# Modulation sums in another form, rotary key columns in two passes, another order in the first FFN products

### What does this kernel compute?

```python
mod = jax.nn.silu(c) @ w_ada + b_ada                  # c: one vector per stream; w_ada 1024 x 6144
sh1, sc1, g1, sh2, sc2, g2 = jnp.split(mod[:, None, :], 6, axis=-1)
h = rms_norm(x, norm_mix_g) * (1 + sc1) + sh1
proj = h @ w_in                                       # c_q 768, c_kv 256, k_r 32, u 512, g_b 512, g_c 512
c_q, c_kv, k_r, u, g_b, g_c = jnp.split(proj, [i1, i2, i3, i4, i5], axis=-1)
latent = rms_norm(c_kv, kv_norm_g)
k_rope_new = apply_rope(k_r[:, :, None, :], pos)[:, :, 0, :]
# attention over latent and k_rope_new; y_conv = g_b * (3-tap convolution of g_c * u)
x = x + g1 * (jnp.concatenate([attn, y_conv], axis=-1) @ w_out)
h = rms_norm(x, norm_ffn_g) * (1 + sc2) + sh2
x = x + g2 * ((jax.nn.silu(h @ w_gate) * (h @ w_up)) @ w_down)
```

### Which lines change?

Three things are changed.

- The modulation sums. ScalarE makes the first step (k = 0) of both streams; VectorE makes the other seven, and then one reduction that transposes 32 x 32 blocks and writes 16 columns of sums for each block of w_ada to `MSUM`. The sums over the four partition groups are gathered by four products with `SEL`: once for blocks 0 to 11 before the last step of the first output product, and once for 12 to 15 after the first c_kv group. GpSimd makes `SEL`. The bias of blocks 12 to 15 is now added after that group, and the loads of the rotary tables and of the c_q slots wait for it.
- The rotary key. The slot holds the high parts of 64 columns beside their low parts, and two passes take it instead of three; ScalarE copies one half of the result, VectorE adds the other.
- The first FFN products. `half_totals` goes ahead of the last step of product 0, `half_spread` ahead of the last step of the first half of product 1, and the first FFN weights are rounded and split at other places.

```diff
@@ TensorE
-            def ada(n, bank, col, dyn=0):
-
-                pe.wait_ge(acc_ready, 2 * dyn + (2 * n + 6))
-                for m in range(2):
-                    for st in range(2):
-                        mm = pe.matmul(PS[:, bank, bass.ds(col + (2 * m + st), 1)],
-                                       ACC[:, n % 2, st, m * P:(m + 1) * P], ONES[:, 0:1], start=True, stop=True)
-                mm.then_inc(ada_used, 1)
+            def gather_sums(bank, first, end):
+
+                pe.wait_ge(acc_summed, end + 2)
+                pe.wait_ge(key_ends_set, 2)
+                for c in range(4):
+                    mm = pe.matmul(PS[:, bank, 0:4 * (end - first)], SEL[:, c, :],
+                                   MSUM[:, first:end, :].rearrange("p n (q c) -> p (n q) c", c=4)[:, :, c],
+                                   start=(c == 0), stop=(c == 3))
+                mm.then_inc(ada_turned, 1)
...
                 product(G_CONV + n, weights_of(n), h, range(KD))
-                for a in used:
-                    ada(a, 7, 24 * i + 4 * a, 6 * i)
...
+            def before_out(k):
+
+                if k == NJ - 1:
+                    gather_sums(7, 0, 12)
+                pe.wait_ge(y_lo, k + 2)
...
-                    ada(n, 6, 8 * i + 4 * n, 2 * i + 12)
-            for n in range(KKV + 1):
+            for n in range(KKV):
                 begin_slot(S_CKV + n)
                 begin_group(G_CKV + n)
                 product(G_CKV + n, weights_of(S_CKV + n), h, range(KD))
+                if n == 0:
+                    gather_sums(6, 12, 16)
+
+            begin_slot(S_KR)
+            begin_group(G_KR)
+            wk = weights_of(S_KR)[0]
+            for k in range(KD):
+                for n in range(NCH):
+                    for x in h:
+                        mm = pe.matmul(PS[:, NCH * (G_KR % 2) + n, 0:CH], wk[k], x[k][:, n * CH:(n + 1) * CH],
+                                       start=(k == 0 and x is h[0]), stop=(k == KD - 1 and x is h[1]))
+            mm.then_inc(ps_full[G_KR % 2], 1)
             total(G_NKV, SSK, 1)
...
-                    if n == 1 and b == 1:
-                        half_spread(1, 3)
                     for k in range(KH):
+                        if (n, b, k) == (0, 1, KH - 1):
+                            half_totals(1, 21)
+                        if (n, b, k) == (1, 0, KH - 1):
+                            half_spread(1, 3)
                         if q == 0:
                             pe.wait_ge(operand_lo, KD * t + KH * b + k + 1)
                         first_step(n, b, k)
-                if n == 0:
-                    half_totals(1, 21)
@@ ScalarE
+            def begin_sums(n, dyn=0):
+
+                act.wait_ge(ada_loaded[n % 2], 8 * dyn + 16 * (n // 2 + 1))
+                act.wait_ge(acc_summed, dyn + (n + 1))
+                for st in range(2):
+                    act.activation(ACC[:, n % 2, st, :], ADA[:, n % 2, 0, :], ACT.Identity, bias=ZERO,
+                                   scale=CS[:, 0, st:st + 1]).then_inc(acc_begun, 1)
...
+                    begin_sums(n + 1, 6 * i)
                     split_hi(n + 2, G_CONV + n, 3 * i, 3 * i)
...
-            act.activation(in_chunks(CQ[0:64, KQ - 1, :]), chunks(G_KR, slice(0, 64)), ACT.Copy)\
-                .then_inc(ps_free[G_KR % 2], 1)
+            act.activation(in_chunks(CQ[0:KRW, KQ - 1, :]), chunks(G_KR, slice(KRW, P)), ACT.Copy)\
+                .then_inc(k_rope_part, 1)
...
-                if m >= 6:
-                    round_first(m - 6)
+                if m in (4, 5):
+                    round_first(m - 4)
...
-            round_first(4)
             act.wait_ge(summed, 21)
             silu_first(0, 0)
+            round_first(4)
@@ VectorE
-                weighted_sum(ACC[:, n % 2], ADA[:, n % 2], 14 * dyn + (14 * n + 14), acc_ready, ks)
+                acc, ada = ACC[:, n % 2], ADA[:, n % 2]
+                for k in ks[1:] if ks[0] == 0 else ks:
...
+                if ks[-1] == KD - 1:
+                    dve.wait_ge(acc_ready, 2 * dyn + (2 * n + 6))
...
+                    dve.tensor_reduce(sums, acc.rearrange("p s (b i) -> p (s b) i", i=32), AX_X, ALU.add,
+                                      apply_transpose=True).then_inc(acc_summed, 1)
...
-            dve.wait_ge(ada_used, 18)
-            add_bias(6, 40, 8, 3)
             dve.memset(KR[0:64, :], 0.0).then_inc(zeroed, 1)
             dve.memset(SSQ[:], 0.0).then_inc(zeroed, 1)
-            for n in range(KKV):
-                split_lo(S_CKV + n + 1)
+            dve.wait_ge(ada_turned, 6)
+            add_late_bias(6, 40, 8, 3)
+            split_lo(S_CKV + 1)
+            dve.wait_ge(w_hi, S_KR + 1)
+            kr = hi_lo(S_KR)[0]
+            dve.tensor_tensor(kr[:, :, KRW:P], raw(S_KR)[:, :, 0:KRW], kr[:, :, 0:KRW].bitcast(F32), ALU.subtract)\
+                .then_inc(w_lo, 1)
             split_lo(S_KR + 1)
...
+            dve.wait_ge(k_rope_part, 1)
+            dve.tensor_tensor(in_chunks(CQ[0:KRW, KQ - 1, :]), in_chunks(CQ[0:KRW, KQ - 1, :]),
+                              chunks(g, slice(0, KRW)), ALU.add).then_inc(ps_free[g % 2], 1)
...
+                if m in (5, 6):
+                    rest_early(m - 5)
                 for q in ((), (), (0,), (1, 2), (3, 4), (5, 6), (7,), ())[m]:
                     rest_first(q)
-                if m == 6:
-                    rest_early(0)
...
-            for q in range(1, 4):
+            for q in range(2, 4):
                 rest_early(q)
@@ SyncE
-            sp.wait_ge(ada_used, 18)
+            sp.wait_ge(mod_kept, 3)
             sp.dma_start(COS[:], c_cos).then_inc(tables_loaded, 16)
```

More of the change, by code:

```diff
@@ L42 @@
 CHUNK = 64
+KRW = 64
 EPS = 1e-6
@@ L194, in build @@
         ACC0 = at("ACC0", [P, 2, 4 * P], F32, 8 * U + 24576 + 4096)
+        SEL = at("SEL", [P, 4, P], F32, B + 28 * U + 20640)
+        MSUM = at("MSUM", [P, 16, 16], F32, ARENA - 1024)
         PICK = at("PICK", [P, 4], F32, 8 * U + 24576 + 8192)
@@ L304, in build @@
         acc_ready = sem("acc_ready")
-        ada_used = sem("ada_used")
+        acc_begun = sem("acc_begun")
+        acc_summed = sem("acc_summed")
         mod_kept = sem("mod_kept")
@@ L405, in build @@
         a_split = sem("a_split")
-        y_turned = sem("y_turned")
-        y_kept = sem("y_kept")
         states_stored = sem("states_stored")
@@ L619, in _ @@
             sp.wait_ge(past_kept, 3)
-            sp.wait_ge(key_ends_set, 2)
+            sp.wait_ge(key_ends_set, 4)
             def load_key_rows(b):
@@ L655, in _ @@
             assemble(0)
-            sp.wait_ge(key_ends_set, 6)
+            sp.wait_ge(key_ends_set, 8)
             load_key_rows(1)
@@ L711, in _ @@
             for p, n in enumerate(ROWS):
-                sp.wait_ge(y_kept, p + 1)
+                sp.wait_ge(rows_kept, UNITS + p + 1)
                 dst = y_prompt[0, n * P:(n + 1) * P, :] if n < KD else y_sample[0]
@@ L724, in _ @@
         def _(pe):
-            pe.sem_inc(ada_used, 2)
             pe.wait_ge(ident_loaded, 16)
@@ L871, in _, with conv_group @@
                     front_step(1, k - LATE)
-            def conv_group(n, used, i=0):
+            def conv_group(n, i=0):
                 begin_slot(n, 3 * i)
@@ L877, in conv_group @@
                 product(G_CONV + n, weights_of(n), h, range(KD))
-                for a in used:
-                    ada(a, 7, 24 * i + 4 * a, 6 * i)
-            ada(0, 7, 0)
             for n in range(2, 6):
-                conv_group(n, ((), (), (), (1, 2), (3,), (4, 5))[n])
+                conv_group(n)
             with pe.Fori(1, 2) as i:
                 for n in range(6):
-                    conv_group(n, ((), (n - 1, n), (n,))[n % 3], i)
+                    conv_group(n, i)
             y = cut((YH, YL))
[L888 to L895, removed]
-                    ada(n, 6, 8 * i + 4 * n, 2 * i + 12)
-            for n in range(KKV + 1):
+            def before_out(k):
+                if k == NJ - 1:
+                    gather_sums(7, 0, 12)
+                pe.wait_ge(y_lo, k + 2)
+            for n in range(4):
+                begin_slot(S_COUT + n)
+                for m in range(2):
+                    g = G_COUT + 2 * n + m
+                    begin_group(g)
+                    product(g, weights_of(S_COUT + n, NJ, m), y, range(NJ), before=before_out if n + m == 0 else None)
+            for n in range(KKV):
                 begin_slot(S_CKV + n)
@@ L1238, in turn @@
                 if p in (2, 3, 6, 7, 8):
-                    pe.wait_ge(y_kept, {2: 1, 3: 2, 6: 3, 7: 4, 8: 5}[p])
+                    pe.wait_ge(rows_kept, UNITS + {2: 1, 3: 2, 6: 3, 7: 4, 8: 5}[p])
                 for m in range(KD):
@@ L1242, in turn @@
                                       X[:, m, u * P:u * P + r], IDENT[:])
-                mm.then_inc(y_turned, 1)
+                mm.then_inc(rows_turned, 1)
             def last_down():
@@ L1406, in keep @@
```

(57 more changed lines are left out.)

### What did one profiled run look like?

One profiled execution on the slowest core, in us unless ns is written; L12 is line 12 of the kernel. 1 busy time (PEld: TensorE's weight loads), 2 busy tenths in 40 slices (PEclk: granted clock), 3 DMA queues, 4 the chain that ended last, 5 costly groups with the idle time before them and its releaser, 6 DMA issues.

```text
span 1403.3 us, 23871 instructions
## 1 busy us (share of the span) xinstructions
PE 1369.1 (98%) x9660; PEld 1289.3 (92%) x9660; DVE 906.2 (65%) x1445; ACT 436.3 (31%) x705; POOL 46.6 (3%) x40
## 2 busy tenths in 40 slices
PE   7999999999999999999999999999999999999997
PEld 4599999999998676689999999999999999999996
DVE  7789778364564467778775565656556555656566
ACT  4521110124401444345642323223232323232223
POOL 0000000000003122100000000000000000000000
PEclk9999999999999999999999999999999999999999
DMA  9344444611213322030210212021111112111103
GB/s 371 101 135 135 135 136 106 250 36 48 88 19 68 112 74 43 1 107 1 61 35 28 74 45 60 30 60 30 60 45 44 60 30 75 45 58 32 60 30 124
DMA packets 112950, 107.11 MB, mean 76 GB/s; under 512 B 9552, under 2 KB 97192, under 8 KB 112128
## 3 DMA queue, kind: packets, MB, share of 16 engines
q1 hardware_dynamic: 110288, 105.09, 24.6%
q10 hardware_dynamic: 2608, 1.28, 0.3%
HBM read 88.93 MB, written 9.88 MB: 70 GB/s over the span
## 4 chain that ended last, share of the span: by engine, by line
PE 90%; DVE 5%; ACT 2%; DMA 1%; SPq 1%; issue 1%; POOL 0%; DVEq 0%; POOLq 0%
PE PS L1166 29%; PE PS L763 18%; PE PS L1184 17%; PE PS L1076 4%; PE PS L930 4%; PE PS L1056 3%; PE PS L1288 3%; PE PS L1114 2%; PE PS L1267 1%; PE PS L1003 1%; PE PS L862 1%; DMA ADA<-in_w_ada 1%; PE PS L816 1%; PE PS L1023 1%; PE PS L958 1%
## 5 line engine op out<-in xcount | busy, mean ns | idle before, releaser
L2284 DVE TENSOR_TENSOR EL<-HALF_W,EH 128x512 fp32r<-128x512 f32 x163 | 112.1, 688 | 122.8 <-ACT EH L1591 121.8
L1591 ACT ACTIVATE EH<-HALF_W 128x512 fp32r<-128x512 f32 x163 | 102.2, 627 | 256.8 <-PE PS L1184 151.3
L2420 DVE SCALAR_TENSOR_TENSOR X<-PS,MOD,X 128x792 f32<-128x792 f32 (+2 forms) x240 | 125.3, 577 | 70.3 <-PE PS L1184 70.3
L1166 PE MATMUL PS<-HBL_T,EH 128*128 128x264 f32 x640 | 169.7, 285 | 0.0
L1166 PE MATMUL PS<-HBH_T,EH 128*128 128x264 f32 x640 | 169.4, 285 | 0.0
L1184 PE MATMUL PS<-AL,EH 128*128 128x264 f32 x640 | 162.7, 285 | 0.0
L1184 PE MATMUL PS<-AH,EH 128*128 128x264 f32 x640 | 162.3, 284 | 0.0
L763 PE MATMUL PS<-HH,WH 128*128 128x352 f32 x456 | 148.2, 326 | 0.5 <-DVE WL L1871 0.5
L763 PE MATMUL PS<-HL,WH 128*128 128x352 f32 x456 | 146.7, 322 | 0.0
L1166 PE MATMUL PS<-HBH_T,EL 128*128 128x264 f32 x640 | 130.1, 284 | 0.0
L1166 PE MATMUL PS<-HBL_B,EH 128*128 128x264 f32 x480 | 127.2, 285 | 0.0
(11 more groups left out here) (315 smaller groups left out, 2834.7 us busy)
## 6 DMA issues: line engine op xcount, KB each, us to landing
ADA<-in_w_ada SPq DMA_DIRECT2D x22, 1024.0 KB, 5.4
HALF_W<-in_w_gate SPq DMA_DIRECT2D x22, 512.0 KB, 3.7
HALF_W<-in_w_up SPq DMA_DIRECT2D x22, 512.0 KB, 3.9
HALF_W<-in_w_down SPq DMA_DIRECT2D x22, 512.0 KB, 3.8
RAW<-in_w_in SPq DMA_DIRECT2D x20, 512.0 KB, 6.3
x_saved_rows<-X SPq DMA_DIRECT2D x2, 2112.0 KB, 12.3
X<-x_saved_rows SPq DMA_DIRECT2D x4, 1056.0 KB, 6.6
out<-ORW SPq DMA_DIRECT2D x8, 512.0 KB, 2.6
```

What stands on the lines that cost most here:

```text
L1166: mm = pe.matmul(PS[:, 2 * s + n, 0:HQ], w, x[:, k, n * HQ:(n + 1) * HQ], start=(first and w is wh and x is xh), stop=(ends and w is wl), ...
L1591: act.activation(dst if len(src.shape) == 2 else dst.rearrange("p (k c) -> p k c", k=2), src, ACT.Copy)\
L2284: dve.tensor_tensor(el, src, eh.bitcast(F32), ALU.subtract).then_inc(entry_lo, 1)
L2420: ins = dve.scalar_tensor_tensor(dst, src, MOD[:, G2 + m, st:st + 1], dst, ALU.mult, ALU.add)
```

### What were the times without the change?

| | us |
|---|---|
| median of 3 runs (1405.75 to 1407.39) | 1406.61 |
| the profiled execution | 1405.67 |
| its span on the core | 1403.3 |
| TensorE busy in the span | 1369.1 (98%) |
| VectorE busy | 906.2 (65%) |
| ScalarE busy | 436.3 (31%) |

### What was expected?

TensorE was taken to bound the kernel from the front to c_q, until VectorE becomes the limit; 10.9 - 1.2 + 3.9 - 1.4 - 1.9 + 2.5 = 12.8 us, from 1406.6 to 1393.8 us, between 1388.5 and 1400.5.

### What happened to the run time?

The kernel now needs 1.0% less time.

The changed kernel takes 1392.54 us (median of 4 runs, 1391.21 to 1394.74) beside 1406.18 us of the kernel before: a ratio of 0.9899, interval 0.9886 to 0.9911, or 13.6 us less. VectorE begins the last output tile at 1387.39 instead of 1398.77 us, 11.4 us earlier; the profiled execution as a whole is 10.9 us shorter.

The account below looks back on a forecast made before the run.

Parts of the forecast that it names:

- The blocks: Front to c_q: 16 blocks of modulation columns at 0.78 us, less the last and the second gather, save 10.9 us; VectorE takes back 1.2.
- The unpriced reduction: VectorE's modulation sums: one reduction per block replaces two first steps; no row prices it, taken as even.
- the strongest way to the other side: In the 16 blocks: a reduction of about 1.6 us instead of 0.7 takes back some 14 us, about 1408; slower: 0.03.
- The rotary key: Key's group before c_q: two passes of three save 3.9 us; one more VectorE step in the chain behind gives back 1.4.
- The open split: Second c_kv slot: its rest waits for the second gather; bias and split stand open on TensorE, about 1.9 us lost.
- The FFN's first products: Start of the FFN: the 2.7 us wait for the first weights' rest goes, totals and spread come sooner; 2.5 us saved.

### Why was the prediction right?

The forecast was 1393.8 us (1388.5 to 1400.5); the kernel takes 1392.54, 13.6 us under the kernel before. The main cause is TensorE's own time: 16 blocks of four small products that summed the modulation columns over the partitions, about 0.8 us each, are replaced by two gathers. With idle products of the same shape put back in their places the changed kernel took 1403.9 us, and 12.0 us of the gain were gone (by the ratios; 10.6 by the medians), though nothing waited for those products. The other two parts give 2.7 us (the rotary key alone, 0.9981 of the time before) and 4.2 us (the order of the FFN's first products alone, 0.997); the new sums alone, with the costs that they bring, give 5.1 us (0.9964). These three add up to 12.0 us, 1.6 us less than the whole change; each is uncertain by 1.3 to 1.9 us, so that this gap is within the noise.

- **The blocks.** The step said: TensorE hardly waits from the front to c_q, so 15 of the 16 blocks count in full, 11.7 us, less 1.2 us for a VectorE that comes close to its limit. Between the two traces the first c_kv group starts 10.4 us earlier, and 10.5 were forecast. VectorE did go from 85% to 93% busy in the convolution, and at its end TensorE waits 1.4 us for the last rest (0.5 us before). The mechanism is the one forecast; that the size comes out to 0.1 us is luck, because behind that wait the granted clock fell in this execution, which the step did not have: the next 45 products took 9.08 us instead of 7.51.
- **The unpriced reduction.** It was taken as even with the two first steps that it replaces. It takes 712 ns; the two steps took 2 x 347. VectorE's busy time stays the same (906.2 and 909.4 us). This was the strongest way to the other side, and it was closed.
- **The rotary key.** 3.9 us were forecast for the third pass and 1.4 us back for the step added to the chain behind it. Alone, the key's part measured 31.0 instead of 34.9 us, and 15.1 instead of 13.9 us behind it.
- **The open split.** The second c_kv slot's rest was forecast to stand open behind the second gather, for 1.9 us. The wait is 1.6 us, but it costs 3.3 us: after it the granted clock of TensorE is 0.51 for 3.40 us, and the group takes 13.39 us where it takes 11.7. This term was mis-sized. With the split put ahead of the wait, the stretch is 3.3 us shorter and the kernel takes 1389.35 us; with the wait filled by idle products the clock holds at 1.00 and the group takes 11.86 us.
- **The FFN's first products.** 2.5 us were forecast, for one wait of 2.7 us and a sooner spread; the two traces have 3.0 us less between the same instructions. Over many executions the part alone measured 4.2 us. The same wait was followed by a fall of the clock in two other traces that kept it (the first product took 8.85 and 7.60 us instead of 6.09), so that it costs more than its length in some executions.
- **The clock, which no term has.** For the new sums the forecast adds up to 10.9 (the blocks less one and less the second gather) - 1.2 (VectorE) - 1.9 (the open split) = 7.8 us, and alone they measured 5.1; the FFN's order was put at 2.5 and measured 4.2. By an estimate the mean granted clock of the executions accounts for most of both: 0.9948 in the kernel before (28 executions), 0.9919 with the new sums alone (8), 0.9964 with the new FFN order alone (9). Among the 28 the time falls by 0.8 to 1 us for each 0.001 (1404.3 us on average at 0.997, 1408.1 at 0.993), so the clock took 2 to 3 us from the sums and gave 1.3 to 1.6 us to the FFN's order. With the whole change the mean is 0.9942 (4), near that of before: what the clock takes and gives nearly cancels, and that the forecast gain ends 0.8 us from the measured one is in part this luck.
- **The sum.** By the traces: 10.4 us up to c_kv, 0.4 us lost from there to the key's copy (the pass saved, the gather, the open wait and the clock), 1.3 us lost in the chain behind it, 0.3 us lost between there and the FFN, 3.0 us gained in its first products: 11.4 us, in an execution of the changed kernel 2.2 us above its median. The 12.8 us forecast lie between that and the 13.6 us of the medians.

The clock is told by its two levels: 0.51 is half of full speed, 1.2 beside 2.4 GHz. The Trainium skill, "TensorE: Matmul & The Clock Gate", section "What's actually happening", has these two states and says that the clock depends on how busy TensorE has just been. The traces agree: the fall followed a wait in all three that leave it open, and didn't come in the one where idle products filled it.

### What carries over to other kernels?

Where TensorE is the limit, many tiny products cost more than they look: 16 blocks of four one-column products were worth 12 us, and partial sums kept on another engine and gathered once or twice took them off. When a stage is taken off the limiting engine, look at what the new order makes that engine wait for at the seams: a wait of 1.6 us cost 3.3 us, and moving one instruction ahead of a wait gave them back. Before a wait is priced by its length, look at the granted clock of the stretch after it, and where the clock falls in some executions only, at the mean granted clock of all of them: by the estimate above, a part that was measured alone lost 2 to 3 us by it here.

### What did the runs show of the hardware?

- Waits of TensorE of 1.4 to 2.7 us were followed by a stretch at about half the granted clock in some traces and not in others. Behind the 1.6 us after the second gather it fell in all three traces that have it (0.51 for 3.40 us in the changed kernel's); behind the wait of 1.4 us at the convolution's end in one of four; behind the wait of 2.7 us in the FFN in two of three. Each fall cost 1.5 to 2.8 us; the longest, in the FFN with the new sums alone, kept the first products at 0.50 for 5.9 us.
- The reduction that transposes 32 x 32 blocks took 712 ns on 128 x 512 float32 elements, against 691 for a plain subtraction of that size.
- In the 28 executions of the kernel before, those with a mean granted clock of 0.997 took 1403.6 to 1405.0 us and those with 0.993 took 1407.8 to 1408.5.
- TensorE's time for four small float32 products with 128 x 128 weights hardly depends on their columns: 0.78 us with one column each (the old blocks), 0.81 with 16 (the second gather) and 0.86 with 48 (the first, where idle products stood in the old blocks' places).
